# Two late weight tiles on GpSimd's queue, the branch loads one by one among the last attention rows, the gates behind them, and four other places in another order

## The chip, the core and the metric

The kernel runs on one core of one Trainium2 chip. The metric is the device time of one execution in microseconds (us). TensorE (PE) multiplies matrices into eight PSUM banks, VectorE (DVE), ScalarE (ACT) and GpSimd (POOL) work on tiles in SBUF and on the banks, and SyncE (SP) issues most of the DMAs. Each engine goes through its own list of instructions in order; semaphores tie the lists together.

## The reference

Two blocks follow each other on a sequence of 1024 rows of 1024 numbers, all in fp32. The first has two branches (a gMLP and an S5 state space), which gates merge, an output matrix, and an expert-choice layer: each of 16 experts takes its 128 best rows. The second block, cut to what matters here:

```python
def first_block(...):                     # one layer
    ...                                   # gMLP branch, S5 branch, gates
    x = x + merged @ w_out
    x = x + expert_choice_ffn(rms_norm(x, norm2_g), w_router, w_gate, w_up, w_down)
    return rms_norm(x, final_g)

def hybrid_layer(x, c, ...):
    h = rms_norm_2(x, g_pre) * (1 + scale) + shift
    q, k, v, g_att, u, g_lru, merge = jnp.split(h @ w_in, split_at, axis=-1)
    y_a = (dilated_attention(q, k, v) * jax.nn.silu(g_att)) @ w_pa
    u = causal_depthwise_conv(u, conv_w, conv_b)
    y_b = (rg_lru(u, w_rg, b_rg, w_ig, b_ig, lru_lambda) * jax.nn.silu(g_lru)) @ w_pb
    gate_a, gate_b = jnp.split(jax.nn.sigmoid(merge), N_BRANCHES, axis=-1)
    out = (gate_a * y_a + gate_b * y_b) @ w_o
    return x + gate * rms_norm_2(out, g_post)
```

The attention has three groups of four heads; the three outputs of a head are added with weights from the softmax denominators (the "shares" below).

## The kernel before

An fp32 product is made of three matmul passes on rounded parts: high by high, low by high, high by low (lines 1423 to 1425). So each operand is split: a cast makes the high part, and a subtraction makes the low part. ScalarE makes most of the high parts; VectorE and GpSimd make the low parts. TensorE can't begin a product before its low parts are there.

By time the program is: stage 1 (the first block's branches and merge) to about 530 us, the router to 576, the experts to 1690, the projections of the second block to about 2530, the end of the attention to 2667, then w_o, the norm and the output. All weights stream from memory.

*Stage 1.* VectorE computes the S5 state in a loop over two directions, `d` (lines 2801 to 2806, six multiplications and additions each), clears four borders, counts `states_ready`, and then makes the low part of a weight tile of the ring, `tile_low(I_MERGE)` (line 2621). ScalarE's gelu copies `v` and TensorE's output products of the S5 branch wait for `states_ready`. Later `merge_a` and `merge_b` add the gated halves of a row, and `merged_low(first, end)` (line 2879) makes the low parts of merged columns.

*The last attention unit.* Six units of two heads follow each other; each is a walk over 8 blocks of 128 rows. The walk's order is one list of events (`unit_events`, line 186) from which all engines read their own: `S` scores, `E` exponentials on ScalarE (line 2509), `PT` transposed probabilities (copy on line 2518), `O` the product with V (copy on line 2523; SP stores it, line 1180, and loads the next V, line 1055), `prod` the parts of a projection woven into the rows. VectorE's reduction of the scores (line 3330) writes into the block that the O store of an earlier row frees. The last unit carries three other things: the y tiles of the recurrent branch are loaded (lines 1128 and 1134) and cast to `yl_hi` by ScalarE (line 2527); the gates, stored to `gd` by earlier stages, are loaded into SBUF (line 1058: four of `sga`, three of the gates of B); and `spill` (line 1148) stores the last projection's gates to `gd`.

*The turn.* `TURN_ORDER` is B(0,0) to B(2,1), then OT(0) to OT(7), each followed by one of B(3,0) to B(6,1), then B(7,0) and B(7,1). B(f,h) is a bank of y times w_pb (f a block of 128 columns, h a half of the rows), OT(i) turns the combined attention rows of block i. VectorE multiplies a B bank by its gate in `other_branch` (line 3345), and `combine` (lines 3366 to 3371) weighs and adds the three groups' rows, loaded by `load_combined` (line 1062). The weights of B(f, .) are late tile f. There are three buffers for these tiles, so tile n takes the place of tile n - 3: SP loads it when B(n - 3, 1) is full (`load_late`, line 1050), and GpSimd splits it (`late_tile`, lines 1356 and 1358). Then come the A banks (att times w_pa, with their gate, line 3402), `merged2_low` (line 3394) for the low parts of the merged rows, and w_o.

*The end.* For each row block VectorE multiplies by the gate (line 3416), finishes the mean square (3421), takes a reciprocal of ScalarE's root (3423) and scales (3426); SP stores 128 x 1024 numbers (line 1223).

## Time and profile before

| | us |
|---|---|
| runs | 2767.97, 2765.53, 2766.31; median 2766.31 |
| the profiled execution's own time | 2764.47 |
| its span | 2762.7 |
| TensorE busy | 2713.6 (98% of the span) |
| VectorE busy | 1795.4 (65%) |
| ScalarE busy | 1532.3 (55%) |
| GpSimd busy | 1033.1 (37%) |

The span is the time from the first to the last instruction that the profiler saw. Shares are averages over all stages. In the rows below a time in brackets at the end of a row is idle time of that engine in front of the row's first instruction, and the name behind the arrow is what ended it. A count such as x5 means instructions in a row, and the busy time is that of all of them.

### The profile page before, as it was taken

How to read it: one execution, taken by the hardware profiler on the slowest of the kernel's cores; microseconds unless marked ns; L12 is line 12 of the kernel's file. 1: busy time of each engine (PE TensorE's matmuls, PEld its weight loads, DVE VectorE, ACT ScalarE, POOL GpSimd, SP SyncE). 2: the span in 40 equal slices, each digit the busy share in tenths (PEclk: the TensorE clock that was granted, in tenths of full speed). 3: DMA queues.
4: the chain of work that ended last, by engine and by line, in shares of the span. 5: the costliest groups of instructions: out<-in, count | busy, mean ns of one | idle time of the engine just before them, and what ended most of it. 6: DMA issues, size and time to landing. Idle time of an engine off the chain costs nothing.

```text
span 2762.7 us, 35693 instructions
## 1 busy us (share of the span) xinstructions
PE 2713.6 (98%) x12846; PEld 2232.3 (81%) x12846; DVE 1795.4 (65%) x1963; ACT 1532.3 (55%) x1959; POOL 1033.1 (37%) x506
## 2 busy tenths in 40 slices
PE   7999999999999999999999999999999999999999
PEld 6887888668888888888888887997787888887787
DVE  8972113888888888888888897824554444434362
ACT  5231004367777777777777775426566544445321
POOL 0012222012222223222232232738888855554530
PEclk9999999999999999999999999999999999999999
DMA  5021114499999999999999993522222333337441
GB/s 169 26 75 39 38 54 152 176 388 402 388 383 383 382 382 381 386 383 383 383 378 385 384 346 142 184 98 99 93 107 96 116 130 125 124 124 251 137 183 61
DMA packets 168540, 615.81 MB, mean 223 GB/s; under 512 B 21185, under 2 KB 47825, under 8 KB 135409
## 3 DMA queue, kind: packets, MB, share of 16 engines
q1 hardware_dynamic: 162672, 593.23, 57.0%
q0 software_dynamic: 5328, 20.07, 2.6%
q8 instruction: 68, 1.11, 0.2%
q10 hardware_dynamic: 434, 1.08, 0.1%
q14 instruction: 38, 0.31, 0.0%
HBM read 551.30 MB, written 61.97 MB: 222 GB/s over the span
## 4 chain that ended last, share of the span: by engine, by line
PE 89%; DVE 8%; DMA 1%; issue 1%; ACT 1%; POOL 0%; SPq 0%; DVEq 0%; ACTq 0%
PE bank L1757 24%; PE bank L1423 19%; PE bank L1424 18%; PE bank L1425 18%; PE bank L1770 2%; PE bank L1903 1%; PE bank L1926 1%; PE bank L1893 1%; PE bank L1914 1%; PE bank L1820 1%; PE bank L1779 0%; DMA buffer<-in_wstream 0%; DVE heT_lo L3113 0%; DVE buffer L2791 0%; ACT heT_hi L2320 0%
## 5 line engine op out<-in xcount | busy, mean ns | idle before, releaser
L3063 DVE TENSOR_TENSOR slots_lo<-buffer,slots_hi 128x2048 fp32r<-128x2048 f32 x383 | 849.1, 2285 | 101.0 <-ACT slots_hi L2274 101.0
L2274 ACT ACTIVATE slots_hi<-buffer 128x2048 fp32r<-128x2048 f32 x384 | 708.6, 1950 | 40.9 <-PE bank L1757 25.4
L1307 POOL DMA_INDIRECT xacc<-buffer x15 | 276.5, 18435 | 610.5 <-ACT buffer L2342 610.5
L1348 POOL TENSOR_TENSOR w_lo_set<-buffer,w_hi 128x512 fp32r<-128x512 f32 x210 | 301.9, 1469 | 131.1 <-ACT w_hi L2406 129.4
L1757 PE MATMUL bank<-slots_hi,xsT_hi 128*128 128x512 f32 x960 | 256.9, 389 | 3.4 <-DVE xsT_lo L3081 3.4
L1757 PE MATMUL bank<-slots_lo,xsT_hi 128*128 128x512 f32 x960 | 257.4, 390 | 0.0
L1757 PE MATMUL bank<-slots_hi,xsT_lo 128*128 128x512 f32 x960 | 257.3, 390 | 0.0
L1757 PEld LDWEIGHTS bank<-slots_hi,xsT_hi 128*128 128x128 f32 x960 | 180.2, 188 | 41.3 <-issue 3.6
L1757 PEld LDWEIGHTS bank<-slots_hi,xsT_lo 128*128 128x128 f32 x960 | 180.8, 188 | 37.6
L1757 PEld LDWEIGHTS bank<-slots_lo,xsT_hi 128*128 128x128 f32 x960 | 180.6, 188 | 37.6
L1423 PE MATMUL bank<-slots_hi,heT_hi 128*128 128x512 f32 x512 | 202.5, 395 | 3.1 <-DVE heT_lo L3113 3.1
L1424 PE MATMUL bank<-slots_lo,heT_hi 128*128 128x512 f32 x512 | 199.4, 390 | 0.0
L1425 PE MATMUL bank<-slots_hi,heT_lo 128*128 128x512 f32 x512 | 199.4, 389 | 0.0
L3288 DVE TENSOR_TENSOR buffer<-bank,buffer 128x512 f32<-128x512 f32 x90 | 67.2, 747 | 197.7 <-PE bank L1425 197.2
L1423 PE MATMUL bank<-t_hi,w_hi 128*128 128x512 f32 x480 | 191.9, 400 | 0.0
L1425 PE MATMUL bank<-t_hi,w_lo_set 128*128 128x512 f32 x480 | 187.2, 390 | 0.0
L1424 PE MATMUL bank<-t_lo,w_hi 128*128 128x512 f32 x480 | 186.9, 389 | 0.0
L2406 ACT ACTIVATE w_hi<-buffer 128x512 fp32r<-128x512 f32 x210 | 121.1, 623 | 93.9 <-POOL buffer L1340 76.6
L1423 PE MATMUL bank<-hT_hi,w_hi 128*128 128x512 f32 x360 | 146.1, 406 | 0.0
L1425 PE MATMUL bank<-hT_hi,w_lo_set 128*128 128x512 f32 x360 | 140.3, 390 | 0.0
L1424 PE MATMUL bank<-hT_lo,w_hi 128*128 128x512 f32 x360 | 140.2, 390 | 0.0
L2101 ACT ACTIVATE buffer<-bank,buffer 128x512 f32<-128x512 f32 x32 | 22.1, 690 | 195.1 <-PE bank L1425 195.1
(538 smaller groups left out, 5599.2 us busy)
## 6 DMA issues: line engine op xcount, KB each, us to landing
buffer<-in_w_gate SPq DMA_DIRECT2D x128, 1024.0 KB, 7.9
buffer<-in_w_up SPq DMA_DIRECT2D x128, 1024.0 KB, 6.7
buffer<-in_w_down SPq DMA_DIRECT2D x128, 1024.0 KB, 8.6
buffer<-in_wstream SPq DMA_DIRECT2D x154, 512.0 KB, 4.2
gd<-buffer SPq DMA_DIRECT2D x28, 512.0 KB, 3.9
buffer<-gd SPq DMA_DIRECT2D x20, 512.0 KB, 6.5
buffer<-in_x SPq DMA_DIRECT2D x16, 512.0 KB, 8.9
od<-buffer SPq DMA_DIRECT2D x48, 130.0 KB, 2.0
```

The lines of the kernel that those rows point to most:

```text
L1307: nc.gpsimd.indirect_dma_start(out=xacc, out_offset=bass.IndirectOffsetOnAxis(ap=idx_scatter, axis=0), in_=ys, in_offset=None, compute_op= ...
L1348: nc.gpsimd.tensor_tensor(lo, chunk_raw[p % 2][i], hi.bitcast(F32), ALU.subtract).then_inc(chunk_split.sem, 1)
L1423: mm(bank, lhs[0], rhs[0], start=first, stop=False, skip_group_check=goes_on)
L1424: mm(bank, lhs[0], rhs[1], start=False, stop=False, skip_group_check=goes_on)
L1425: return mm(bank, lhs[1], rhs[0], start=False, stop=last, skip_group_check=goes_on)
L1757: last = mm(psum[first_bank + c][:], x[:, k, :], w_[:, c * HALF:(c + 1) * HALF], start=(k == 0 and x is xsT_hi and w_ is w[0]), stop=(k == ...
L1770: last = mm(psum[4 + c][:], x[:, KD - 1, :], w_[:, c * HALF:(c + 1) * HALF], start=False, stop=x is xsT_lo)
L1820: last = mm(bank[:], scB[:, k, :], gate_ring[:, 4 * h:4 * h + 4, k, :], start=(k == 0), stop=(k == KD - 1))
L2274: fn(slots_hi[:, n_ % NH, :], slots[n_ % NS], ACT.Copy).then_inc(slot_high_ready, 1)
L2406: fn(w_hi[n_ % 8], chunk_raw[p % 2][i], ACT.Copy).then_inc(chunk_high.sem, 1)
L3063: tt2(slots_lo[:, place_of(n_), :], slots[n_ % NS], slots_hi[:, n_ % NH, :].bitcast(F32), ALU.subtract).then_inc(slot_split, 1)
L3288: tt2(dst, y_, x_, ALU.add).then_inc(post_done.sem, 1)
```

## The change

Five things are done.

1. Stage 1: `tile_low(I_MERGE)` goes between the two directions of the state loop, and `states_ready` counts each direction; ScalarE's copies 0 and 1 wait for the first count, those from 2 on and TensorE for the second.
2. `merged_low` runs for columns 2 to 4, then `merge_b(7, 0)`, 4 to 8, `merge_b(7, 1)`, 8 to 16, in place of 2 to 7, both merges, 7 to 16.
3. The end of the attention: the y casts stand before the O copy of their row (but in the last row); the near y tiles (0 to 3) are loaded one after each of the O stores of rows 2 to 5; the seven gate loads and the last spill follow the last O stores; late tiles 3 and 4 are loaded by GpSimd's queue; the first `other_branch` stands behind the shares' computation.
4. `merged2_low(14)` stands ahead of the last A bank's gate multiplication.
5. In the last stage the mean-square step stands ahead of the gate multiplication, and the last row block is scaled and stored in two halves.

The core of the diff:

```diff
@@ -206,9 +206,12 @@
             events += product_events(q + 1, tt - 4)
         elif tt >= 6:
             events.append(("B0", tt - 6))
+        columns = {2: (4,), 3: (5, 6), 4: (7,), 5: (0,), 6: (1,), 7: (2, 3)}.get(tt, ()) if last else ()
+        if tt < NT - 1:
+            events += [("y", c) for c in columns]
         events.append(("O", u, tt))
-        if last:
-            events += [("y", c) for c in {2: (4,), 3: (5, 6), 4: (7,), 5: (0,), 6: (1,), 7: (2, 3)}.get(tt, ())]
+        if tt == NT - 1:
+            events += [("y", c) for c in columns]
     if last:
         events += [("act", q), ("spill", q)]
     return events
...
@@ -1125,27 +1135,12 @@
                         prod_done.wait(sp, 7 * p + 1)
                         y_stored.wait(sp, 16 * 16)
                         for c in range(4, 8):
-                            sp.dma_start(yl_raw(c), halves(yld[c])).then_inc(hs_loaded[1].sem, 16)
+                            sp.dma_start(yl_raw(c), halves(yld[c])).then_inc(hs_loaded.sem, 16)
                         for j in range(2):
                             gates_stored[j].wait(sp, stores_to(j, N_PAIRS - 1))
-                    if p == N_PAIRS - 1 and i == 3:
-                        prod_done.wait(sp, 7 * p + 4)
-                        for c in range(4):
-                            sp.dma_start(yl4[:, c], yld[c]).then_inc(hs_loaded[0].sem, 16)
-                    if p == N_PAIRS - 1 and i == 5:
-                        prod_done.wait(sp, 7 * p + 6)
-                        for f in range(4):
-                            load_gate(sga[:, f], GATE_ROW["gatt"] + f, sga_loaded)
...
@@ -1180,12 +1175,23 @@
                     sp.dma_start(rows, Ost[:, n % 4]).then_inc(o_stored[n % 4], 16)
                     if n + 3 < NT * UNITS:
                         load_value(n + 3)
+                    if u == UNITS - 1 and 2 <= tt < 6:
+                        prod_done.wait(sp, 7 * (N_PAIRS - 1) + 4)
+                        sp.dma_start(yl4[:, tt - 2], yld[tt - 2]).then_inc(near_loaded[tt // 2 - 1].sem, 16)
 
             for i in range(4):
                 sp.wait_ge(o_stored[i], 16 * 2 * UNITS)
             load_stats(2, 1)
-            for tt in range(4):
-                load_combined(tt)
+            load_combined(0)
+            load_combined(1)
+            spill(N_PAIRS - 1)
+            prod_done.wait(sp, 7 * N_PAIRS)
+            for f in range(3):
+                load_gate(merged2_4[:, f], GATE_ROW["GB"] + f, gb_loaded[0])
+            for f in range(4):
+                load_gate(sga[:, f], GATE_ROW["gatt"] + f, sga_loaded)
+            load_combined(2)
+            load_combined(3)
             load_gate(merged2_4[:, 3], GATE_ROW["GB"] + 3, gb_loaded[1])
             sp.dma_start(GATE, gate_d).then_inc(gate_row_moved.sem, 16)
             for j in range(2):
@@ -1197,7 +1203,7 @@
                 if key[0] == "OT" and 1 <= key[1] + 1 <= 4:
                     sp.wait_ge(comb_used, key[1] + 1)
                     load_combined(key[1] + 4)
-                if key[0] == "B" and key[2] == 1 and key[1] < 7:
+                if key[0] == "B" and key[2] == 1 and 1 < key[1] < 7:
                     b2.wait_full(sp, key)
                     load_late(key[1] + 3)
...
@@ -1350,7 +1360,10 @@
             def late_tile(n):
 
                 raw, hi, lo = late_place(n)
-                late_loaded[n % 3].wait(pool, 16 * (n // 3 + 1))
+                if n in (3, 4):
+                    late_by_pool[n - 3].wait(pool, 16)
+                else:
+                    late_loaded[n % 3].wait(pool, 16 * (n // 3 + (n < 3 or n % 3 == 2)))
                 if n < 3:
                     prod_done.wait(pool, 7 * (N_PAIRS - 1) + (2, 4, 7)[n])
                 nc.gpsimd.tensor_copy(hi, raw).then_inc(late_high.sem, 1)
...
@@ -1387,6 +1400,10 @@
                 branch_low(c)
             late_tile(1)
             late_tile(2)
+            for n_ in (3, 4):
+                b2.wait_full(pool, ("B", n_ - 3, 1))
+                pool.dma_start(late_raw[n_ % 3].rearrange("p k n -> p (k n)"), a["wstream"][I_LATE + n_]).then_inc(
+                    late_by_pool[n_ - 3].sem, 16)
             late_tile(3)
             attention_low(0)
             late_tile(4)
...
@@ -2087,8 +2104,9 @@
                 fn(dst.rearrange("p a b -> p (a b)"), bank[:], ACT.Copy).then_inc(drained1["act"], 1)
             tile_high(I_MERGE)
             tile_high(I_MERGE + 1)
-            act.wait_ge(states_ready, 1)
             for tt in range(NT):
+                if tt in (0, 2):
+                    act.wait_ge(states_ready, 1 + tt // 2)
                 bank = b1.wait_full(act, ("v", tt))
                 fn(vn[:, tt, :], bank[:], ACT.Gelu).then_inc(drained1["act"], 1)
 
@@ -2523,7 +2541,10 @@
                     fn(Ost[:, m_ % 4, 0:256], bank[:, 0:256], ACT.Copy).then_inc(drained2["act"], 1)
                 elif kind == "y":
                     c = event[1]
-                    hs_loaded[c // 4].wait(act, 64)
+                    if c < 4:
+                        near_loaded[c // 2].wait(act, 32)
+                    else:
+                        hs_loaded.wait(act, 64)
                     fn(halves(yl_hi[:, c]), yl_raw(c), ACT.Copy).then_inc(yl_high_ready, 1)
 
             act.wait_ge(d_ready, 1)
@@ -2804,11 +2825,13 @@
                 step(tt2(tm, xR, yI, ALU.mult))
                 step(tt2(oI, xI, yR, ALU.mult))
                 step(tt2(oI, oI, tm, ALU.add))
+                if d == 0:
+                    dve.sem_inc(states_ready, 1)
+                    tile_low(I_MERGE)
             for z_ in (zR, zI):
                 step(v.memset(z_[:, 0:8, 0], 0.0))
                 last = v.memset(z_[:, 8:16, P - 1], 0.0)
             last.then_inc(states_ready, 1)
-            tile_low(I_MERGE)
             output_table(1, 1)
             v.tensor_copy(M[24], M[23]).then_inc(C_ready, 1)
             step(tt2(Dt[0:16], ident[0:16, 0:16].unsqueeze(1).to_broadcast([16, SG, 16]),
@@ -2909,10 +2932,11 @@
             merge_a(7, 0)
             merged_low(0, 2)
             merge_a(7, 1)
-            merged_low(2, 7)
+            merged_low(2, 4)
             merge_b(7, 0)
+            merged_low(4, 8)
             merge_b(7, 1)
-            merged_low(7, 16)
+            merged_low(8, 16)
 
             def residual(tt, c):
 
...
@@ -3344,7 +3368,6 @@
                 gb_loaded[(f > 2) + (f > 3)].wait(dve, (48, 16, 64)[(f > 2) + (f > 3)])
                 tt2(merged2(f, h), bank[:], merged2(f, h), ALU.mult).then_inc(drained2["dve"], 1)
 
-            other_branch(0, 0)
             dve.wait_ge(stats_loaded, 16 * UNITS)
             most = al[:, :, :, :, 0:2]
             step(tt2(mx_, most[:, 0], most[:, 1], ALU.max))
@@ -3370,6 +3393,7 @@
                 step(tt2(o[:, 0], o[:, 0], o[:, 1], ALU.add))
                 tt2(o[:, 0], o[:, 0], o[:, 2], ALU.add).then_inc(O_scaled, 1)
 
+            other_branch(0, 0)
             combine(0)
             other_branch(0, 1)
             combine(1)
@@ -3397,13 +3421,15 @@
             for n_, key in enumerate(A_ORDER):
                 f, h = key[1:]
                 bank = b2.wait_full(dve, key)
+                if n_ == 15:
+                    merged2_low(14)
                 ga_loaded[f % 2].wait(dve, 16 * (f // 2 + 1))
                 gate = mt2[f % 2][:, h * HALF:(h + 1) * HALF]
                 tt2(gate, bank[:], gate, ALU.mult).then_inc(drained2["dve"], 1)
                 b2.wait_drained(dve, key)
                 b2.wait_drained(dve, ("B", f, h))
                 tt2(merged2(f, h), merged2(f, h), gate, ALU.add).then_inc(merged2_ready, 1)
-                if n_:
+                if 0 < n_ < 15:
                     merged2_low(n_ - 1)
             merged2_low(15)
 
@@ -3413,17 +3439,20 @@
                 dve.wait_ge(squares_done, 16 + n_ + 1)
                 if n_ == 0:
                     gate_row_moved.wait(dve, 32)
+                s0, s1, m_ = osum[:, 2 * tt:2 * tt + 1], osum[:, 2 * tt + 1:2 * tt + 2], msq[:, tt:tt + 1]
+                if c:
+                    stt(m_, s1, 1.0 / DM, m_, ALU.mult, ALU.add).then_inc(msq_ready, 1)
                 tt2(oS[tt % 4][:, cs], bank[:], GATE[:, cs], ALU.mult).then_inc(drained2["dve"], 1)
-                s0, s1, m_ = osum[:, 2 * tt:2 * tt + 1], osum[:, 2 * tt + 1:2 * tt + 2], msq[:, tt:tt + 1]
                 if c == 0:
                     step(ts(m_, s0, 1.0 / DM, EPS, ALU.mult, ALU.add))
                     continue
-                stt(m_, s1, 1.0 / DM, m_, ALU.mult, ALU.add).then_inc(msq_ready, 1)
                 dve.wait_ge(root_ready, 2 + tt + 1)
                 step(v.reciprocal(rinv[:, tt:tt + 1], root[:, tt:tt + 1]))
                 dve.wait_ge(x_moved[tt], 80)
                 b2.wait_drained(dve, ("wo", tt, 1))
-                stt(xf4[tt], oS[tt % 4], rinv[:, tt:tt + 1], xf4[tt], ALU.mult, ALU.add).then_inc(out_ready, 1)
+                for rows in (slice(0, DM),) if tt < NT - 1 else (slice(0, HALF), slice(HALF, DM)):
+                    stt(xf4[tt][:, rows], oS[tt % 4][:, rows], rinv[:, tt:tt + 1], xf4[tt][:, rows], ALU.mult,
+                        ALU.add).then_inc(out_ready, 1)
 
 
 
```

`late_raw` are the three buffers of the late tiles, `late_by_pool` two semaphores for the two loads.

GpSimd's list at the end of the attention, before: the splits of late tiles 2, 3 and 4 (cast, then low part), and the attention rows' low parts.

```order
L1356 CAST late_hi<-buffer 128x1024 [waits vn_ready,slot_loaded8]
L1358 TENSOR_TENSOR late_lo<-buffer,late_hi 128x1024 [waits merged_ready]
L1356 CAST late_hi<-buffer 128x1024 [waits slot_loaded6]
L1358 TENSOR_TENSOR late_lo<-buffer,late_hi 128x1024 [waits merged_ready]
L1370 TENSOR_TENSOR att_lo<-buffer,att_hi 128x4x128 [waits att_high_ready]
L1356 CAST late_hi<-buffer 128x1024 [waits slot_loaded7]
```

After, the same place.

```order
L1369 CAST late_hi<-buffer 128x1024 [waits vn_ready,slot_loaded8]
L1371 TENSOR_TENSOR late_lo<-buffer,late_hi 128x1024 [waits merged_ready]
L1405 DMA buffer<-in_wstream 128x1024 [waits full2] x2
L1369 CAST late_hi<-buffer 128x1024 [waits rows_loaded]
L1371 TENSOR_TENSOR late_lo<-buffer,late_hi 128x1024 [waits merged_ready]
L1383 TENSOR_TENSOR att_lo<-buffer,att_hi 128x4x128 [waits att_high_ready]
L1369 CAST late_hi<-buffer 128x1024 [waits router_loaded]
```

The two loads stand ahead of the cast of late tile 3, and wait for B banks; the casts of late tiles 3 and 4 wait for semaphores of their own.

SP's list in the rows of the last unit, before (od are O stores, vd V loads, yld y tiles, gd gates).

```order
L1055 DMA buffer<-vd 128x256
L1134 DMA buffer<-yld 128x1024 [waits vn_ready]
L1134 DMA buffer<-yld 128x1024 x3
L1180 DMA od<-buffer 128x260 [waits act_drained2]
L1055 DMA buffer<-vd 128x256
L1180 DMA od<-buffer 128x260 [waits act_drained2]
L1055 DMA buffer<-vd 128x256
L1058 DMA buffer<-gd 128x1024 [waits vn_ready]
L1058 DMA buffer<-gd 128x1024 x3
L1180 DMA od<-buffer 128x260 [waits act_drained2]
L1055 DMA buffer<-vd 128x256
L1058 DMA buffer<-gd 128x1024 [waits vn_ready]
```

After, from the same row on.

```order
L1059 DMA buffer<-vd 128x256
L1175 DMA od<-buffer 128x260 [waits act_drained2]
L1059 DMA buffer<-vd 128x256
L1180 DMA buffer<-yld 128x1024 [waits vn_ready]
L1175 DMA od<-buffer 128x260 [waits act_drained2]
L1059 DMA buffer<-vd 128x256
L1180 DMA buffer<-yld 128x1024 [waits vn_ready]
L1175 DMA od<-buffer 128x260 [waits act_drained2,vn_ready]
L1059 DMA buffer<-vd 128x256
L1180 DMA buffer<-yld 128x1024 [waits vn_ready]
L1175 DMA od<-buffer 128x260 [waits act_drained2]
L1180 DMA buffer<-yld 128x1024 [waits vn_ready]
```

The four y loads are spread over four rows, and the seven loads from gd are gone from between the O stores.

SP's list behind the last O stores, before.

```order
L1180 DMA od<-buffer 128x260 [waits act_drained2] x3
L1148 DMA gd<-buffer 256x1x512 [waits bra_ready]
L1148 DMA gd<-buffer 256x1x512
L1066 DMA buffer<-od 128x8x4 [waits o_stored2,o_stored3,o_stored1,o_stored0]
L1062 DMA buffer<-od 128x3x256 x8
L1058 DMA buffer<-gd 128x1024
L1190 DMA buffer<-gate_d 128x1024
L1195 DMA buffer<-gd 128x2x512 [waits h2_stored,scan_loaded]
L1195 DMA buffer<-gd 128x2x512 x3
L1050 DMA buffer<-in_wstream 128x1024 [waits full2] x3
L1062 DMA buffer<-od 128x3x256 [waits comb_used]
L1062 DMA buffer<-od 128x3x256
```

After.

```order
L1175 DMA od<-buffer 128x260 [waits act_drained2] x2
L1076 DMA buffer<-od 128x8x4 [waits o_stored2,o_stored3,o_stored1,o_stored0]
L1066 DMA buffer<-od 128x3x256 x4
L1073 DMA gd<-buffer 256x1x512 [waits bra_ready]
L1073 DMA gd<-buffer 256x1x512
L1062 DMA buffer<-gd 128x1024 [waits vn_ready]
L1062 DMA buffer<-gd 128x1024 x6
L1066 DMA buffer<-od 128x3x256 x4
L1062 DMA buffer<-gd 128x1024
L1196 DMA buffer<-gate_d 128x1024
L1201 DMA buffer<-gd 128x2x512 [waits h2_stored,scan_loaded]
L1201 DMA buffer<-gd 128x2x512 x3
```

The spill and seven gate loads stand between two halves of the loads from od (the combines), and one load of a late tile by SP is left where there were three.

## Rows read from the trace of the kernel before

**Rows 1.** The page, chain that ended last: shares of the span by engine.
```profile
PE 89%; DVE 8%; DMA 1%; issue 1%; ACT 1%; POOL 0%; SPq 0%; DVEq 0%; ACTq 0%
```

**Rows 2.** Busy time by stretch, expert stage: stretch, length, engines' busy (count), clock, DMA, GB/s.
```profile
800.00:1700.00 900.00, 896.10 (x4071) 736.08 (x4070) 784.03 (x569) 690.78 (x579) 267.09 (x35) 1.00 0.97 372
```

**Rows 3.** TensorE in order of time: start, busy, instruction; [idle before, what ended it].
```profile
149.06 0.50 PE L1423 MATMUL bank<-hT_hi,ring_hi 128*128 128x512 f32 x1 [1.70 <-DVE ring_lo L2621]
...
433.65 0.50 PE L1423 MATMUL bank<-ring_hi,merged_hi 128*128 128x512 f32 x1 [0.92 <-DVE merged_lo L2879]
...
2522.35 0.71 PE L1926 MATMUL bank<-buffer 128*128 128x128 f32 x4 [1.03 <-ACT buffer L2518]
...
2525.67 0.68 PE L1926 MATMUL bank<-buffer 128*128 128x128 f32 x4 [0.72 <-issue]
...
2527.27 0.44 PE L1914 MATMUL bank<-buffer 128*128 128x128 f32 x2 [0.92 <-ACT buffer L2509]
...
2530.91 0.68 PE L1926 MATMUL bank<-buffer 128*128 128x128 f32 x4 [1.80 <-issue]
...
2565.73 0.50 PE L1423 MATMUL bank<-yl_hi,late_hi 128*128 128x512 f32 x1 [3.75 <-POOL late_lo L1358]
...
2673.70 0.50 PE L1423 MATMUL bank<-out_hi,merged_hi 128*128 128x512 f32 x1 [1.25 <-DVE hT_lo L3394]
```

**Rows 4.** VectorE in stage 1, around the state loop.
```profile
139.97 1.22 DVE L2801 TENSOR_TENSOR buffer<-buffer 128x1016 f32<-128x1016 f32 x1
...
147.79 1.21 DVE L2621 TENSOR_TENSOR ring_lo<-buffer,ring_hi 128x1024 fp32r<-128x1024 f32 x1
```

**Rows 5.** VectorE's five low parts, and GpSimd beside them.
```profile
425.83 4.52 DVE L2879 TENSOR_TENSOR merged_lo<-buffer,merged_hi 128x512 fp32r<-128x512 f32 x5
...
424.59 2.80 POOL L1247 TENSOR_TENSOR ring_lo<-buffer,ring_hi 128x1024 fp32r<-128x1024 f32 x1 [0.61 <-ACT ring_hi L2008]
```

**Rows 6.** SP, VectorE, ScalarE in the last unit, and the gate rows' DMA times.
```profile
2516.39 1.74 SPq L1058 DMA_DIRECT2D buffer<-gd  x4
...
2517.55 0.42 DVE L3330 TENSOR_REDUCE buffer<-buffer 128x2 f32<-128x256 f32 x1 [3.41 <-DMA od<-buffer]
...
2520.98 1.05 ACT L2527 ACTIVATE yl_hi<-buffer 128x1024 fp32r<-128x1024 f32 x1
...
2525.37 0.42 DVE L3330 TENSOR_REDUCE buffer<-buffer 128x2 f32<-128x256 f32 x1 [3.52 <-DMA od<-buffer]
...
DMA to landing us min/median/max: 3.1/7.5/11.2
```

**Rows 7.** Busy time of a stretch in which the last B halves run.
```profile
2550.00:2560.00 10.00, 10.00 (x45) 8.27 (x45) 4.95 (x8) 6.70 (x23) 0.00 (x0) 1.00 1.06 390
```

**Rows 8.** Around late tile 3, and DMA issues of GpSimd's queue.
```profile
2542.54 0.69 DVE L3345 TENSOR_TENSOR buffer<-bank,buffer 128x512 f32<-128x512 f32 x1 [6.18 <-PE bank L1425]
...
2549.97 1.41 SPq L1050 DMA_DIRECT2D buffer<-in_wstream  x1
...
2561.83 1.04 POOL L1356 CAST late_hi<-buffer 128x1024 fp32r<-128x1024 f32 x1 [27.69 <-DMA buffer<-in_wstream]
...
buffer<-in_wsT POOLq DMA_DIRECT2D x1, 512.0 KB, 3.7
...
buffer<-h2d,buffer POOLq DMA_INDIRECT x16, 9.1
...
xacc<-buffer POOLq DMA_INDIRECT x15, 26.4
```

**Rows 9.** VectorE's last two low parts ahead of w_o.
```profile
2672.96 1.47 DVE L3394 TENSOR_TENSOR hT_lo<-buffer,merged_hi 128x512 fp32r<-128x512 f32 x2
```

**Rows 10.** VectorE and SP at the end of the kernel.
```profile
2757.10 0.69 DVE L3416 TENSOR_TENSOR buffer<-bank,buffer 128x512 f32<-128x512 f32 x1 [4.76 <-ACT buffer L2573]
...
2758.33 1.28 DVE L3426 SCALAR_TENSOR_TENSOR buffer<-buffer 128x1024 f32<-128x1024 f32 x1
...
2759.64 0.33 SPq L1223 DMA_DIRECT2D out<-buffer  x1
```

More of the change, by code:

```diff
@@ L803, in build_program @@
         late_loaded = [Later(slot_loaded[i], SLOT_END) for i in (6, 7, 8)]
+        late_by_pool = [Later(rows_loaded, 16), Later(router_loaded, 16)]
         ga_loaded = [Later(slot_loaded[i], SLOT_END) for i in (9, 10)]
@@ L807, in build_program @@
         gb_loaded = [Later(tile_loaded[i], tile_end(i)) for i in (6, 7, 8)]
-        hs_loaded = [Later(tile_loaded[i], tile_end(i)) for i in (9, 10)]
+        near_loaded, hs_loaded = [Later(tile_loaded[i], tile_end(i)) for i in (9, 0)], Later(tile_loaded[10], tile_end(10))
         y_loaded, y_stored = Later(tile_loaded[11], tile_end(11)), Later(tile_loaded[12], tile_end(12))
@@ L1063, in load_combined, with spill @@
                         "g p e -> p g e")).then_inc(comb_loaded[tt % 4], 16)
+            def spill(p):
+                gates_made.wait(sp, GATE_PAIRS.index(p) + 1)
+                row, t = GATE_ROW[PAIRS[p][0]] + 2 * PAIRS[p][1], TEMPS_SET[p]
+                for f in range(2):
+                    sp.dma_start(halves(gd[row + f]), temps[t][:, 2 * f:2 * f + 2]).then_inc(gates_stored[t].sem, 16)
             def load_stats(g, b):
@@ L1220, in _ @@
                 sp.dma_start(xf4[tt], xfd[tt * P:(tt + 1) * P, :]).then_inc(x_moved[tt], 16)
-            for tt in range(NT):
+            for tt in range(NT - 1):
                 sp.wait_ge(out_ready, tt + 1)
                 sp.dma_start(out[tt * P:(tt + 1) * P, :], xf4[tt]).then_inc(out_stored, 16)
-            sp.wait_ge(out_stored, 16 * NT)
+            for h in range(2):
+                cs = slice(h * HALF, (h + 1) * HALF)
+                sp.wait_ge(out_ready, NT + h)
+                sp.dma_start(out[(NT - 1) * P:, cs], xf4[NT - 1][:, cs]).then_inc(out_stored, 16)
+            sp.wait_ge(out_stored, 16 * (NT + 1))
         @block.gpsimd
```

15 lines of the change are left out of this document (4 added, 11 removed).

## Prediction

> **What bounds the kernel now.** I read four views in this order: the chain of waits, the busy times of stretches, TensorE's own instructions with the idle time in front of each, and then, at each idle row, the instructions of the engines it waited for. In the chain the reader is to see that 89% of the span is TensorE following itself [rows 1]. A stretch of the expert stage shows it busy for 896 of 900 us at a granted clock of 1.00, that is at the 2.4 GHz level [rows 2]. So whatever the change saves elsewhere counts only if TensorE was standing still for it. Eight idle rows lie next to edited code [rows 3]: 1.70 us before a low part of the ring (stage 1), 0.92 us before a low part of the merged rows, four in the walk of the last attention unit, 3.75 us before a late weight tile, 1.25 us before a low part ahead of w_o. The four sum to 1.03 + 0.72 + 0.92 + 1.80 = 4.47 us. All eight come to 12.09 us, and behind TensorE's last matmul lies a tail that is edited too. This is the most that the change can take.
>
> **The change part by part.**
>
> *Stage 1.* TensorE's 1.70 us end with VectorE's low part at 147.79 [rows 4]. In front of it stand the two halves of a state loop, and the second half is six steps such as the one of 1.22 us, some 7 us in all [rows 4]. The change puts the low part between the halves, so it is ready about 7 us earlier and the wait goes; the six steps end 1.21 us later than now. ScalarE's third copy and TensorE's reading of the states wait for the count of the second half, and TensorE has matmuls of the merge tile to run until then. Later waits of stage 1 could take it back: bounds 0 and 1.70. I take 1.70, because the rows between show TensorE behind itself.
>
> *Low parts of the merged rows.* VectorE's five low parts took 4.52 us together while a GpSimd subtraction of 2.80 us ran [rows 5]. Now two are done, then a merge, four more, and the other merge. The low part that TensorE waits for no longer has a merge of two operations (about 1.3 us) in front of it. It is worth at most the 0.92; the fifth part is then just in time, to 0.1. I take 0.8, bounds 0.5 and 0.92.
>
> *The walk of the last unit.* SP's queue carries, between the O stores, four loads of the y branch and seven gate loads; four of the latter stand at 2516.39 [rows 6]. VectorE then waits 3.41 and 3.52 us for the stores of attention rows that queue behind them [rows 6], and these waits are handed on through ScalarE's exponentials to TensorE's 0.92; the two rows of 0.72 and 1.80, which no engine released, stand at the matmuls that read V tiles, loaded by the same queue. The 1.03 is ScalarE's: a y cast of 1.05 us at 2520.98 stands in front of the copy that TensorE needs [rows 6]. After the change no gate load stands among the rows, the y loads come one by one, and the casts stand before the O copy and not before that one. The cast still takes ScalarE 1.05 us in a row, so I leave 0.55 us of the four, half of that cast, and take 3.9. Upper bound 4.47. Lower bound: the cast of y tile 0 is now ahead of an O copy and waits for two loads that were issued one and two rows earlier. Loads of this size in this stretch took 3.1 to 11.2 us from issue to landing [rows 6]. At the slowest, the cast stands some 7.5 us, and the O copy, its bank, and TensorE's next row behind it: 3.9 - 7.5 = -3.6.
>
> What covered the gate loads is gone: they now follow the last O stores. Up to the first three gates of B these are four combine loads of 384 KB, two stores and three loads of 512 KB, 4096 KB or 4.2 MB, at the 390 GB/s that the queues move here [rows 7] 10.8 us; from the walk's last row, about 2531 [rows 3], they land at 2542 to 2544. VectorE multiplies by the first gate at 2542.54 now [rows 8], and after the change only behind the share sums, ahead of the first combine. TensorE asks for that combine in OT(0), just before late tile 3, at 2561.4. With the sums and one combine between, some 12 us are left, and I cost it at nothing; without this cover a late gate would hold OT(0) by its whole delay. All that SP carries in this stretch ends at about 2562 as before, since the bytes are the same.
>
> *Late tile 3.* B(0,0) is full at 2542.54 [rows 8]. B(0,1) is full 12 matmuls later; 45 of them take 10.00 us here [rows 7], so 2.7 us, at 2545.2. From there the buffer of late tile 3 is free. SP reaches the load only at 2549.97, because it is still issuing combines and gates; the tile lands at 2561.83, where GpSimd's cast starts [rows 8], and TensorE starts at 2565.73 [rows 3]: 11.9 us of transfer and 3.9 us of cast, subtraction and hand-over. Without the wait TensorE would have started at 2565.73 - 3.75 = 2561.98, 16.8 us after B(0,1). So the wait is gone if the load takes under 16.8 - 3.9 = 12.9 us from there. GpSimd is idle for 27.69 us up to the cast [rows 8], so it can issue at once; ahead of the cast it now also issues late tile 4, for which it waits for B(1,1), 24 matmuls or 5.3 us after B(0,1); that is before the landing. The trace has no plain load on its queue under this load. The nearest rows: a plain load of the same 512 KB early in the kernel, 3.7 us; a gather of 512 KB on that queue, 9.1 us; a scatter with addition, 26.4 us [rows 8]. I take the gather, since it ran beside the experts' full traffic: 9.1 is under 12.9, gain 3.75. At 26.4 the wait grows by 13.5 - 3.75 = 9.75, the lower bound.
>
> The Trainium skill has a rule that speaks against this ("SBUF — State Buffer", section "SBUF: two separate sides"): the descriptors of a DMA on GpSimd's queue are written by GpSimd, which cannot do so while VectorE holds the port pair that both share, and a transfer of 620 ns then takes 3100. By that page, as an estimate, the load would take 9.1 + 2.5 = 11.6 us, and the sum would stand, with 1.3 us to spare in place of 3.8. No run here shows a plain load beside VectorE's copies yet. It is the reason to price a lost gain as a rival below.
>
> Late tile 4 is issued 5.3 us later by the same queue and needed a B tile later; it has the same margin and no price. The two loads leave SP's queue, so its later loads come a little earlier; nothing waits there now.
>
> *Low part 14.* The 1.25 us end when VectorE's first of two low parts, 1.47 us together from 2672.96, is done [rows 9]. The change puts this one ahead of the last gate multiply and addition, which take longer than 1.25. The last low part is needed only by the second half of the row blocks. Gain 1.1, bounds 0 and 1.25, since the matmul then waits for nothing else that shows.
>
> *Tail.* The gate multiply of 0.69 us at 2757.10 stands in front of the small step that ScalarE's root waits for. Now that step comes first and the root runs beside the multiply: the last scaling can start when the multiply (2757.10 + 0.15 + 0.69 = 2757.94, then the reciprocal of some 0.1) is done, so 0.28 earlier than 2758.33. The scaling of 1.28 us [rows 10] becomes two of 0.64. The store of the first half is issued while the second is scaled, and the last store moves 256 KB and not 512. I take 0.28 + 0.42 = 0.7, the second number a choice between nothing and most of a halved store; bounds 0.2 and 1.2.
>
> *Sum.* 1.70 + 0.8 + 3.9 + 0 + 3.75 + 1.1 + 0.7 = 11.95 us. Against the profiled execution's own 2764.47 us that is 2752.5. The runs shown have their median at 2766.31, 1.84 above it, so I forecast 2754.3. The own range of this case is 2752 to 2757: upwards any one or two of the small terms at their lower ends, downwards the upper ends together, 0.57 + 0.12 + 0.15 + 0.5 = 1.3, and 1 us for the median itself.
>
> **The rivals.** (a) The walk keeps its waits: ScalarE stands at a y cast instead of VectorE at a store. For it speaks that the casts now come before the O copy and wait for loads of up to 11.2 us; against it that the median is 7.5 with seven gates queued before, which are gone. The 3.9 are lost: 2758.2. (b) Stage 1's gains are taken back by later waits of the same stage: 1.70 + 0.8 lost, 2756.8. For it, that the second half of the states ends 1.2 us later; against, that TensorE has work of its own up to there. (c) The late tile gains nothing, since GpSimd's queue is as slow as SP's was: 2754.3 + 3.75 = 2758.1. (d) The other side: GpSimd's queue is slow under full traffic. The wait for late tile 3 is x - 12.9 for a transfer of x, so the change turns to a loss when this exceeds 11.95, from x = 24.9 on. Only the scatter's 26.4 reaches this; with it the time is 2754.3 + 13.5 = 2767.8. Against it, the scatter reads and writes memory for each row, and this load does not. (e) The change does not do what it says: the waits move to the next row, since the loads and casts are the same in number; 2764 to 2767. Against it, the waits end at different engines.
>
> **How the numbers follow.** Chances: forecast 0.60, (a) 0.13, (b) 0.10, (c) 0.06, (d) 0.05, (e) 0.04, and 0.02 for a loss that none of them names. What a measurement can tell from no change is about 0.2%, 5.5 us. Faster than 2760.8 are the forecast and (a) to (c), 0.89, less 0.04 where two of these come together: 0.85. Within 5.5 us are these 0.04, (e) with 0.04, and (d) with 0.03, at prices near the scatter's: 0.11. Slower, beyond 2771.8, are the rest of (d), from a transfer of 30 us on, and the unnamed: 0.04. The range of 2751.0 to 2761.5 holds the forecast with the upper ends of its terms and (a) to (c) one at a time, (a) and (c) together nearly (2762.0); 0.15 is left out.
>
> **What will show it.** Right: the idle rows of 1.70, 0.92, 3.75 and 1.25 are gone or under 0.3, the four of the walk are under 1 us together, the late cast starts before 2558 less what was gained earlier, and the time from the last matmul to the end is 0.7 shorter. Wrong, step by step: ScalarE's y cast with idle time ended by a DMA, and TensorE behind it (a); new TensorE idle rows between 150 and 530 us (b); GpSimd's cast of late tile 3 still behind a DMA beyond 12.9 us after B(0,1) (c, d); VectorE's first gate multiply ended by a gate load after 2555. Two of these at once would put the time outside the range.

## Result and profile after

The changed kernel takes 2751.76 us in the median of its first runs (2750.02 to 2753.18), the kernel before 2766.38 beside it: ratio 0.9941, 95% interval 0.9930 to 0.9951. Two more sets gave 0.9943 (0.9929 to 0.9956) and 0.9949 (0.9935 to 0.9962). The forecast, 2754.3 on 2766.31, was a ratio of 0.9957: 12.0 us. Measured on the same base the gain is 16 us in the first set, 2750.0, and 14 to 16 in the others. That is faster than forecast, and by the first set just under the range's lower end; the forecast's ratio lies outside the intervals of the first two sets and inside that of the third. (The ratio is not the quotient of the two medians named here, which lie 14.6 us apart.)

The profiled executions tell another story at first: 2764.47 before and 2753.18 after, 11.3 us, about the 11.95 of the sum. The kernel before and the changed one were therefore profiled again. The table has the lengths of stretches from one landmark of TensorE to the next, taken from the start times of its instructions, in us.

| stretch | before | before, 2nd | after | after, 2nd | after, 3rd |
|---|---|---|---|---|---|
| to the first matmul | 15.20 | 15.71 | 14.82 | 15.32 | 14.86 |
| stage 1, to the router | 512.63 | 512.43 | 509.81 | 509.60 | 509.95 |
| router to the last unit's walk | 1972.81 | 1972.29 | 1973.29 | 1972.90 | 1973.51 |
| walk to OT(0) | 60.75 | 60.71 | 57.01 | 56.40 | 56.75 |
| OT(0) to OT(1), with late tile 3 | 9.96 | 12.34 | 5.91 | 5.91 | 5.92 |
| OT(1) to the A banks | 52.35 | 52.35 | 52.35 | 52.35 | 52.35 |
| A banks to w_o | 43.70 | 43.94 | 44.75 | 43.76 | 43.52 |
| w_o to its last matmul | 88.49 | 88.48 | 87.43 | 87.46 | 86.87 |
| last matmul's start to the end | 6.81 | 6.75 | 6.03 | 6.00 | 5.97 |

The row to look at is OT(0) to OT(1). Without a wait it is 5.91 us. Before, it was 9.96 in one execution and 12.34 in the other, though the idle time in front of late tile 3 is 3.75 us in both.

Busy times of this stretch (its ends, its length, then PE, PEld, DVE, ACT, POOL, granted clock, DMA share, GB/s), in the kernel before:

```profile
2561.39:2571.35 9.96, 6.21 (x29) 4.92 (x28) 4.61 (x4) 4.14 (x13) 8.86 (x5) 1.00 0.49 154
```

The same stretch in the second profile of the kernel before:

```profile
2561.14:2573.48 12.34, 8.59 (x29) 6.69 (x28) 4.60 (x4) 4.14 (x13) 8.77 (x5) 0.72 0.38 125
```

And TensorE in it (start, busy, instruction; idle time and releaser in brackets):

```profile
2565.48 0.79 PE L1423 MATMUL bank<-yl_hi,late_hi 128*128 128x512 f32 x1 [3.75 <-POOL late_lo L1358]
...
2566.08 0.63 PE L1424 MATMUL bank<-hT_hi,late_hi 128*128 128x512 f32 x1
...
2570.34 0.53 PE L1425 MATMUL bank<-yl_hi,late_lo 128*128 128x512 f32 x1
...
2570.71 0.40 PE L1423 MATMUL bank<-yl_hi,late_hi 128*128 128x512 f32 x1
```

The granted clock just behind the wait is 0.50 (same columns as above):

```profile
2565.40:2568.00 2.60, 2.52 (x6) 2.04 (x7) 0.57 (x1) 1.39 (x5) 2.60 (x3) 0.50 0.66 222
```

So after the 3.75 us TensorE goes on at the 1.2 GHz level: from 2565.48 to 2570.71 it starts twelve matmuls in 5.2 us, 0.43 us apart but for the first, and from there on they are 0.22 to 0.24 apart. In the first profile the same twelve take 2.9 us. The stretch is 2.4 us longer for this, on top of the idle time. The first profile of before, on which the prediction was worked out, is an execution in which this did not happen. After the change the stretch has no wait and no low clock:

```profile
2554.93:2560.84 5.91, 5.91 (x29) 4.89 (x28) 3.65 (x4) 5.91 (x21) 2.77 (x3) 1.00 1.04 390
```

What answers to [rows 3] after: of the eight idle rows two are left in another form, and a small third one. TensorE:

```profile
2522.09 0.71 PE L1943 MATMUL bank<-buffer 128*128 128x128 f32 x4 [0.81 <-ACT buffer L2536]
...
2657.94 0.47 PE L1440 MATMUL bank<-out_hi,merged_hi 128*128 128x512 f32 x1 [1.07 <-issue]
...
2663.16 0.50 PE L1440 MATMUL bank<-out_hi,merged_hi 128*128 128x512 f32 x1 [0.18 <-DVE hT_lo L3418]
```

What answers to [rows 8], GpSimd's list (two issues, then the cast of late tile 3), and the DMA table's row for its two loads (count, KB each, median us to landing):

```profile
2539.07 0.60 POOL L1405 DMA_DIRECT2D buffer<-in_wstream  x1 [9.45 <-PE bank L1442]
...
2544.51 0.53 POOL L1405 DMA_DIRECT2D buffer<-in_wstream  x1 [4.84 <-PE bank L1442]
...
2546.73 1.28 POOL L1369 CAST late_hi<-buffer 128x1024 fp32r<-128x1024 f32 x1 [1.69 <-DMA buffer<-in_wstream]
```

```profile
buffer<-in_wstream POOLq DMA_DIRECT2D x2, 512.0 KB, 7.3
```

The load of late tile 3 is issued at 2539.07, right when B(0,1) is full, and lands 7.6 us later (that of late tile 4 takes 7.0); the cast starts at 2546.73 and the low part is done at 2550.81. OT(0) is at 2554.93, so the tile is split 4 us before it is needed.

VectorE, for [rows 4], [rows 6], [rows 8] and [rows 10]: the ring's low part, two reductions of the walk, the first gate multiply and the first combine's last addition, the gate multiply of the A banks that waits, and the last rows.

```profile
139.95 1.23 DVE L2642 TENSOR_TENSOR ring_lo<-buffer,ring_hi 128x1024 fp32r<-128x1024 f32 x1 [0.16 <-DVE buffer L2827]
...
2515.31 0.42 DVE L3354 TENSOR_REDUCE buffer<-buffer 128x2 f32<-128x256 f32 x1
...
2519.17 0.42 DVE L3354 TENSOR_REDUCE buffer<-buffer 128x2 f32<-128x256 f32 x1
...
2543.90 0.69 DVE L3369 TENSOR_TENSOR buffer<-bank,buffer 128x512 f32<-128x512 f32 x1 [8.91 <-DMA buffer<-gd]
...
2545.22 0.69 DVE L3394 TENSOR_TENSOR buffer<-buffer 128x512 f32<-128x512 f32 x1
...
2630.54 0.69 DVE L3428 TENSOR_TENSOR buffer<-bank,buffer 128x512 f32<-128x512 f32 x1 [4.25 <-DMA buffer<-gd]
...
2746.59 0.16 DVE L3444 SCALAR_TENSOR_TENSOR buffer<-buffer 128x1 f32<-128x1 f32 x1 [4.76 <-ACT buffer L2594]
...
2746.66 0.69 DVE L3445 TENSOR_TENSOR buffer<-bank,buffer 128x512 f32<-128x512 f32 x1
...
2747.49 1.42 DVE L3454 SCALAR_TENSOR_TENSOR buffer<-buffer 128x512 f32<-128x512 f32 x2
```

The low part is made at 139.95 where it started at 147.79. The reductions no longer wait for O stores (3.41 and 3.52 before). The last scaling is two instructions, and SP's two stores are at

```profile
2748.27 1.00 SPq L1233 DMA_DIRECT2D out<-buffer  x2
```

### The profile page after: what moved, and what is told of

The parts are those of the page before. It is cut to its first block, busy times and chain, and to the rows that moved or that the text cites. A ratio compares the mean times of both kernels' runs of the same rounds, so it can differ in the third digit from the quotient of the medians.

```text
span 2751.4 us, 35698 instructions
## 1 busy us (share of the span) xinstructions
PE 2713.4 (99%) x12846; PEld 2233.2 (81%) x12846; DVE 1812.9 (66%) x1964; ACT 1532.8 (56%) x1959; POOL 1035.1 (38%) x508
## 4 chain that ended last, share of the span: by engine, by line
PE 92%; DVE 4%; issue 1%; ACT 1%; DMA 1%; SPq 0%; DVEq 0%; POOLq 0%; ACTq 0%
PE bank L1774 24%; PE bank L1440 20%; PE bank L1442 20%; PE bank L1441 20%; PE bank L1787 2%; PE bank L1920 1%; PE bank L1943 1%; PE bank L1910 1%; PE bank L1931 1%; PE bank L1837 0%; PE bank L1796 0%; DVE heT_lo L3137 0%; ACT heT_hi L2338 0%; DMA buffer<-gd 0%; PE bank L1626 0%
```

## The experiments

Each kernel was timed against the kernel before on the same chip; the medians of before were 2768.22, 2767.52 and 2767.96 us in the three groups.

**The kernel before again.** No edit.

> The kernel before against itself. Theory 1 (the terms of the sum are right in the trace, 11.3 us between the two profiled executions, and the 3 us more between the medians are the spread of executions): ratio 1.000 within 0.001, single times spread over 2 to 4 us, and the span of this profile differs from 2762.7 by up to 2 us. Theory 2 (the medians are exact, the profiled execution of before was a rare quick one): spread under 1 us around 2766.4.

2768.20 against 2768.22, ratio 0.9999 (0.9990 to 1.0008); single runs from 2765.6 to 2769.7. The profile is the second column of the table. Theory 1 held on the spread but not on its reason: this execution is 2.4 us longer than the first, as much as the low clock at late tile 3 cost in it.

**The changed kernel again.** No edit.

> The changed kernel once more. Theory 1: the median lies 11 to 15 us under before, single times spread over 2 to 4 us; the idle row ahead of w_o (1.07 us, ended by nothing that the profile names) and the 0.18 us at the low part move with the landing of the gate load that VectorE waits for (9.0 us in the first profile): where it lands in 8 us, TensorE is 1 us quicker there. Theory 2: the same 14.6 us again, within 0.5, and the same 1.07 us.

2751.84, 16.4 under before. Its landmarks differ from the first profile's in the A banks (43.76 against 44.75), as theory 1 said, and nowhere by over 0.7 otherwise. The runs spread less (2751.5 to 2752.7).

**Only the two late tiles.** The edit is the part of the change at `late_tile`, at GpSimd's two loads and at SP's loop:

```diff
-                if key[0] == "B" and key[2] == 1 and key[1] < 7:
+                if key[0] == "B" and key[2] == 1 and 1 < key[1] < 7:
```

> The kernel before with late tiles 3 and 4 by GpSimd's queue and nothing else. If the term is right: the 3.75 us wait at late tile 3 goes, the load takes 7 to 10 us from B(0,1), 3.7 to 4.1 us under before, 2762.5. Rival: beside SP's gates and combines, which still fill the queues here, the load takes over 13 us and the gain is under 2 us.

2761.70, 6.5 us less, ratio 0.9979 (0.9970 to 0.9988). In the median that is more than the term, but the interval, 3.3 to 8.3 us, holds the term too. In the profile OT(0) to OT(1) is 5.91 us at a clock of 1.00: neither idle time nor low clock is left.

**Only the attention part.** The edit is the change's events, SP's y loads, gates and spill, ScalarE's waits and the moved `other_branch`, with the late tiles left to SP.

> The kernel before with the attention part alone: y loads one by one, y casts ahead of the O copy, gates and spill behind the rows, the first gate product behind the shares; late tiles 3 and 4 stay in SP's queue. If the terms add: 3.7 us under before at the walk, nothing lost behind, 2762.6. Rival (the two parts hang together): SP comes to late tile 3 only behind the gates that now follow the rows, some 14 us after B(0,1), where the wait is 13 to 19 us minus what the emptier queue gives back: TensorE stands 6 to 10 us at late tile 3 in place of 3.75, and the kernel is no faster than before or slower, 2764 to 2769.

2770.72, 2.5 us slower, ratio 1.0010 (1.0001 to 1.0019). The walk gave its gain: 56.25 us to OT(0). But SP comes to the load of late tile 3 at 2551.91, the first of three:

```profile
2551.91 5.13 SPq L1053 DMA_DIRECT2D buffer<-in_wstream  x3
```

GpSimd's cast then waits 32.90 us, until 2564.89:

```profile
2564.89 1.04 POOL L1361 CAST late_hi<-buffer 128x1024 fp32r<-128x1024 f32 x1 [32.90 <-DMA buffer<-in_wstream]
```

The stretch from OT(0) to OT(1), same columns as above:

```profile
2556.52:2576.45 19.93, 8.65 (x29) 6.71 (x28) 2.58 (x4) 4.13 (x13) 7.95 (x5) 0.66 0.58 213
```

19.93 us: 5.9 of work, 11.28 of idle time, and 2.7 behind it, where matmuls start 0.43 apart. The rival was right in kind; the wait and the time lie beyond its 6 to 10 us and 2764 to 2769. The gates, moved behind the rows, stand ahead of the late tile in SP's queue; this part of the change is a loss without the other.

**The wait filled.** In the kernel before:

```diff
                     f, h = key[1:]
+                    if key == ("B", 3, 0):
+                        spare = b2.wait_free(pe, key)
+                        for k in range(4, 9):
+                            three_passes(spare[:], (yl_hi[:, k % 8, 0:P], yl_lo(k % 8)[:, 0, 0:P]),
+                                         (yl_hi[:, k % 8, 0:HALF], yl_lo(k % 8)[:, 0]), True, True)
                     late_split.wait(pe, f + 1)
```

> The kernel before with one addition: ahead of its wait for late tile 3, TensorE does 15 matmuls that nobody reads, 3.4 us, into the bank that it is about to fill. The tile comes no earlier. Theory 1 (after a wait of 3.75 us TensorE often goes on at the lower clock level: 12 matmuls of 0.43 us in place of 0.23, 2.4 us, as in the second profile of before and not in the first): with TensorE busy the granted clock stays at 1.00, the turn from OT(0) to OT(1) takes 10 us in each execution, and the median lies 1.5 to 2.5 us under before. Theory 2 (the clock has nothing to do with the wait): no difference, within 0.5 us.

2765.81 against 2767.52, 1.7 less; the ratio, 0.9995 (0.9985 to 1.0004), does not exclude no difference. So the time does not settle between the theories. The profile shows in this stretch what theory 1 says: TensorE does useless work where it stood, and the clock stays at 1.00.

```profile
2562.61:2571.93 9.32, 9.32 (x45) 7.71 (x43) 5.48 (x4) 4.15 (x13) 8.93 (x5) 1.00 0.46 150
```

This execution lost time elsewhere. Its walk to OT(0) took 62.7 us in place of 60.7: TensorE waited 2.64 us for ScalarE in the walk's last rows, and behind that the granted clock was 0.50 from 2529.80 to 2533.20. No other profile has a low clock there.

```profile
2528.95 0.44 PE L1914 MATMUL bank<-buffer 128*128 128x128 f32 x2 [2.64 <-ACT buffer L2514]
```

**Only stage 1**, the edits of the state loop and of `merged_low`.

> The kernel before with the two edits of stage 1 alone (low part between the directions, order of the merged low parts). If the terms are right and pass through: the rows of 1.70 and 0.92 us gone, 2.5 to 2.7 us less at the router's first matmul and at the end: 2765.6 against 2768.2. Rival: taken back by the router's gathers or the experts' first weights, under 1 us.

2764.42, 3.1 less, 0.9989 (0.9979 to 0.9998, that is 0.6 to 5.8 us). Both idle rows are gone, and from the first matmul to the router it takes 509.80 us, 2.7 less than the two columns of before. Its OT(0) to OT(1) shows the low clock for a part:

```profile
2559.38:2570.95 11.57, 7.82 (x30) 6.07 (x28) 4.61 (x4) 4.14 (x13) 8.88 (x5) 0.85 0.43 135
```

**Only the end**, `merged2_low(14)` and the last rows.

> The kernel before with the low part 14 and the last rows' order alone. The terms: 1.1 for the low part and 0.7 for the tail, 1.8 us less: 2766.4. Rival (read in the first profile of after): TensorE then waits at w_o's first matmul for GpSimd's low part of the output weights instead, and of the 1.1 only 0 to 0.5 is left; 0.7 to 1.2 us less.

2766.65, 0.9 less, 0.9996 (0.9987 to 1.0005): not told from no change. In its profile w_o takes 87.42 us and the tail 6.00, so both terms are there, 1.1 and 0.8; at w_o's start TensorE waits 0.37. The low clock is there too: behind 3.85 us of idle time, 2.8 us are lost.

```profile
2560.82:2573.38 12.56, 8.71 (x29) 6.76 (x28) 4.71 (x4) 4.13 (x13) 8.73 (x5) 0.73 0.39 123
```

**Tiles and attention part together.**

> The kernel before with the attention part and the two late tiles by GpSimd's queue together, without stage 1 and without the end. Alone the tiles gave 6.5 us (2761.7 against 2768.2) and the attention part lost 2.5. Theory 1 (the parts need each other, and the wait at late tile 3 cost its 3.75 us and, in most executions, some 2 us of lower clock behind it): 3.7 for the rows, 4.05 for the tile, 2 for the clock, 9.5 to 10 us under before. Rival (no clock): 7.5 to 8.

2757.64 against 2767.96, 10.3 less, ratio 0.9963 (0.9949 to 0.9976); the interval, 6.6 to 14.1 us, holds theory 1 and the rival. In the profile OT(0) to OT(1) takes 5.92 us at a clock of 1.00. Added up from the two alone it would be 4.0. Together with stage 1's 3.1 and the end's 0.9 it is 14.3, near the whole change's 14.6 to 16.4.

**Late tile 3 made late again**, in the changed kernel:

```diff
             for n_ in (3, 4):
-                b2.wait_full(pool, ("B", n_ - 3, 1))
+                b2.wait_full(pool, ("B", 2, 0))
```

> The changed kernel with one number other: GpSimd issues its two loads when B(2,0) is full and not B(0,1) and B(1,1), 10.7 us later for late tile 3. With 7.0 us for the load (its median in the changed kernel) and 3.9 behind it TensorE waits 5 to 6 us after OT(0). Theory 1 (a wait of this length brings the lower clock behind it): another 2.4 us on top, at a granted clock of 0.5, 7.5 to 8.5 us over the changed kernel. Rival: the wait alone, 5 to 6 us.

2760.75 against the changed kernel's 2753.34 beside it, 7.4 more. TensorE:

```profile
2562.24 0.79 PE L1440 MATMUL bank<-yl_hi,late_hi 128*128 128x512 f32 x1 [6.68 <-POOL late_lo L1371]
...
2562.84 0.63 PE L1441 MATMUL bank<-hT_hi,late_hi 128*128 128x512 f32 x1
...
2566.83 0.40 PE L1442 MATMUL bank<-yl_hi,late_lo 128*128 128x512 f32 x1
```

```profile
2554.97:2569.82 14.85, 8.17 (x29) 6.39 (x28) 2.58 (x4) 4.13 (x13) 7.95 (x5) 0.77 0.81 301
```

14.85 us in place of 5.92: 6.68 idle, and 2.25 behind it while matmuls start 0.43 apart. The wait came back, longer than expected because the load now took 8.7 us, and the low clock with it; in the profile the idle time alone is too small for the 8.93. The 7.4 of the medians lies between the two, and nearer to the 6.68: here it is the profile that shows the clock, not the median.

**The changed kernel a third time.**

> The changed kernel beside the next one, on the same chip. 11 to 16 us under before, single times within 3 us; no idle row over 0.3 us at late tile 3, and a granted clock of 1.00 from OT(0) to OT(1) in this profile too.

2753.34, 0.9949; OT(0) to OT(1) 5.92 at a clock of 1.00, the third execution without a drop in this stretch.

**Half of the output weights behind two gates**, run twice, in the changed kernel:

```diff
-            for h in range(2):
-                for j in range(4):
-                    sp.dma_start(out_raw[h][:, j], ...).then_inc(out_loaded[h].sem, 16)
+            load_out(0)
             for f in range(2, 8):
...
                 load_gate(mt2[f % 2], GATE_ROW["GA"] + f, ga_loaded[f % 2])
+                if f == 3:
+                    load_out(1)
```

> The changed kernel with one more edit: the last four of the eight output weight tiles are issued by SP behind the gates GA 2 and 3 instead of ahead of them. Theory: VectorE's chain through the A banks waits 4.25 us for GA 2, which queues behind these loads and lands 9.0 us after its issue; with half of the traffic ahead it lands in 4 to 6 us, VectorE is 3 to 5 us ahead, the low parts of w_o are ready, and the 0 to 1.25 us at w_o's start and at the low part are gone in every execution: 0.3 to 1.2 us under the changed kernel, 2751. Rival: the second half of the output tiles now comes too late for the second four row blocks, or GA 3 and late tile 11 do; slower by 1 to 3 us.

> The version with the last four output weight tiles behind GA 2 and 3, once more, beside the changed kernel on the same chip. Theory: 0.3 to 1.2 us under it in the median, and no idle row at w_o's start. Rival: no difference within the spread, since only some executions have that row.

2751.20 (0.9940, 0.9927 to 0.9954) and 2752.05, the latter beside the changed kernel's 2753.34. SP issues four output tiles, the gate, and four more tiles later:

```profile
2613.62 2.23 SPq L1217 DMA_DIRECT2D buffer<-in_wstream  x4
...
2621.35 0.33 SPq L1062 DMA_DIRECT2D buffer<-gd  x1
...
2626.43 2.28 SPq L1217 DMA_DIRECT2D buffer<-in_wstream  x4
```

Issue to landing of the gates in this stretch, this kernel and the changed one:

```profile
DMA to landing us min/median/max: 3.4/3.5/4.6
```

```profile
DMA to landing us min/median/max: 3.3/3.5/9.0
```

The slowest gate lands in 4.6 us (6.8 in the second run) in place of 9.0, VectorE no longer waits for it, A banks to w_o is 43.52 in both profiles and w_o 86.82 and 86.81. The changed kernel's third profile has 43.52 and 86.87 without this edit. The first run's median is the lowest here, the second lies among the changed kernel's three (2751.76 to 2753.34), and 1.3 us beside the changed kernel is within the spread of five runs: not settled.

## Why the prediction was right and where it was not

**What bounds.** Right: the eight idle rows were where the time lay, and no later wait took over as a whole.

**Stage 1 and the low parts.** 2.5 forecast, 2.6 to 2.8 found, and no wait in stage 1 takes it back: rival (b) fell. Behind stage 1 a little seems lost: the stretch from the router to the walk takes 1971.8 to 1973.7 us in the seven profiles with the old stage 1, mean 1972.8, and 1972.9 to 1974.1 in the seven with the new one, mean 1973.5. These 0.7 us lie at no single row. The granted clock accounts for most of them. From 525 to 585 us, around the router, it is 0.94, 0.91 or 0.89, depending on the execution. Seven profiles have 0.89 and take 1973.3 to 1974.1; the two of them with the old stage 1 (1973.5 and 1973.7) lie among the five with the new one. Four have 0.91 and take 1972.5 to 1972.9. Of the three at 0.94, the two with the old stage 1 take 1971.8 and 1972.3, and the delayed tile, 1973.9, does not fit. Why the new stage 1 meets the lowest value more often is open.

**The walk.** 3.9 forecast; 60.7 became 57.0, 56.4 and 56.75: 3.7 to 4.3. Rival (a) is there in small. ScalarE's cast of y tile 0 waits 1.05 us for its load, and the copy that TensorE needs comes later:

```profile
2520.43 1.06 ACT L2548 ACTIVATE yl_hi<-buffer 128x1024 fp32r<-128x1024 f32 x1 [1.05 <-DMA buffer<-yld]
...
2521.66 0.37 ACT L2536 ACTIVATE buffer<-bank 128x256 f32<-128x256 f32 x1
```

TensorE stands 0.81 us for it here, 0.57 in the third profile, under 0.3 in the second. The loads came in time to about 1 us; the 7.5 us of the lower bound did not come up.

**The cover of the gates.** The first gate's multiply waits until 2543.90, 8.91 us on the load. With the 6.5 us by which this kernel is ahead at OT(0), I had it at 2536 to 2538. The queues moved 322 GB/s from the first combine's issue, at 2529.3, to there, less than the 390 of the sum, but the first combine's last addition, at 2545.22, is done 9 us ahead of OT(0), and it cost nothing, as said.

**Late tile 3.** The mechanism was right and the load cheaper than priced (7.6 us, not the gather's 9.1). The size was not. This is the step that failed: "9.1 is under 12.9, gain 3.75". It priced the wait at its idle time and put what comes behind it at nothing. The wait cost its 3.75 us of idle time, 0.3 at the restart, and in four of five profiled executions 1.6 to 2.5 us more at the lower clock. Five profiles have the wait without the filler (the two of before, stage 1 alone, the end alone, and the attention part alone with its longer wait): the stretch less 5.91 and less the idle time leaves 0.3, 2.7, 1.9, 2.8 and 2.7 us. The one of 0.3 is the execution that I worked from. The delayed tile gave 2.25 in the other direction. So five of the six profiles with a wait there have the drop behind it, and none of the eight without one has it in this stretch.

From this follows the second half of the same miss. "The runs shown have their median at 2766.31, 1.84 above it, so I forecast 2754.3" took the distance between profile and median as a constant of the measurement. Part of it, as far as the profiles tell, was the low clock, which stands behind the wait in most executions and not in that one, and which the change takes away. The granted clock of each run over its whole length points the same way: of 77 runs of before 54 have 0.996 or less and take 2768.6 us in the mean, and 23 have more and take 2766.4; of the changed kernel's 15, 13 have 0.997 or more. That figure does not tell where in a run the clock was low, so how much of the 1.84 this is stays open. The five remainders above are 2.1 in the mean. With the term at 3.75 + 2.1 the sum is 14.05, and against the median's 2766.31 that is 2752.3. The medians of the three sets, 14.6 to 16.4 us apart, show 0.5 to 2.3 more, for which no row was found.

The Trainium skill describes this ("TensorE: Matmul & The Clock Gate", section "HAM oscillation — how this bites in real kernels"): a wait for a DMA throttles TensorE again, and its next work starts at half clock. Four of the five profiles with this wait agree, 0.43 us a matmul against 0.23, and one, with the same 3.75 us, does not; the prediction did not draw on it, since its one profile showed a clock of 1.00.

The rule that the prediction weighed, "SBUF — State Buffer", section "SBUF: two separate sides", of the Trainium skill, would have had the load take 11.6 us by the prediction's estimate; it took 7.6. VectorE was idle for 4.8 of these (up to 2543.90) and made no copies in the rest, so no run here tests the rule.

**The low part 14.** 1.1 forecast. The wait went from the low part to w_o's first row, 1.07 us, in the first profile. TensorE starts at 2657.94, when GpSimd's fourth low part of the output weights is done (2655.38 + 2.46 = 2657.84):

```profile
2655.38 2.46 POOL L1389 TENSOR_TENSOR out_lo<-buffer,out_hi 128x1024 fp32r<-128x1024 f32 x1 [3.57 <-ACT out_hi L2576]
```

GpSimd waits for ScalarE's casts, these wait for VectorE's chain through the A banks, and this chain was late because GA 2, a gate of the A banks, landed after 9.0 us. In the others it landed in 7.8 and 7.1, and A banks and w_o together took 131.22 and 130.39 against 132.2 and 132.4 before. So 0 to 1.9 us, by the landing of one load.

**The tail.** 0.7 forecast, 0.72 to 0.84 found.

**The sum.** In the profiles 11.3, then 15.3 (second of before to second of after): the difference of 4.0 is the low clock, 2.4, the A banks and w_o, 1.2, and the walk, 0.6, less small ones. Rivals (c), (d) and (e) fell. One was missing: that the two halves of the attention's end need each other, shown by the parts alone, +2.5 and -6.5 but -10.3 together.

## What to carry to other kernels

A wait of TensorE can cost more than its idle time, and its row does not show that: look at the granted clock behind each long wait, and in more than one execution, before you price it. A load moved behind others in a queue pushes back whatever stands behind these; here it needed the late tiles on another queue first. The distance between a profiled execution and the median may be part of what a change removes.

## Not expected of the hardware

After the same 3.75 us of idle time (3.85 in one) the granted clock stayed at 1.00 in one execution and fell to the lower level in three, with 1.6 to 2.5 us lost over the first. A plain load of 512 KB on GpSimd's queue took 7.6 us while all queues together moved 411 GB/s, less than the 11.9 that SP's own queue needed for the same tile, with its earlier loads ahead.
